# A fused trunk layer on eight cores: another way for w_in and for part of w_down to reach SBUF as bf16

## The diff under test

`w_in` no longer goes through GpSimd's casting DMA. SyncE's queue loads its six column groups as f32 into places that other buffers use later (`win_f`), and GpSimd copies the first four of each group's eight row blocks to bf16, VectorE the last four. The memory tokens' norm and the state rows of the convolution move behind the whole projection of tile 0. GpSimd issues the first five of the `w_up` casts behind the last of its copies and the rest in tiles 1 and 2. Of `w_down`, only 10 of the 22 row blocks are still cast to `dn_d`; the other 12, in six pairs (0, 3, 7, 8, 9, 10), are loaded by GpSimd's queue with the cast straight to their places in `wdn`, at about the points where SyncE's queue loaded them from `dn_d`. The decode tile's projection ends with u, where it ended with v. Cut to its core:

```diff
+        win_cols = {'q': (256, 768), 'f': (768, 1280), 'g': (1792, 2304), 'u': (0, 256), 'v': (1280, 1792), 'qx': (2304, 2560)}
+        win_at = {'q': 163648, 'f': 180032, 'g': 196416, 'u': 98112, 'v': 171840, 'qx': 114496}
+        win_f = {c: Region(nc, win_at[c], win_at[c] + 32 * (b - a))("win_f_" + c, [128, 8, b - a]) for c, (a, b) in win_cols.items()}
...
-        d_wu = sig('d_wu', 16); d_win = [sig('d_win%d' % i, 16) for i in range(5)]
+        d_win = {c: sig('d_win_' + c, 16) for c in win_cols}; wc_dve, wc_pool = sig('wc_dve'), sig('wc_pool')
...
-            pe.wait_ge(d_win[0](0))
+            pe.wait_ge(wc_dve('q')); pe.wait_ge(wc_pool('q'))
...
-            pe.wait_ge(d_win[4](0))
-            if t == 0:
-                pe_start(rotation)
+            pe.wait_ge(wc_dve('qx')); pe.wait_ge(wc_pool('qx'))
             for j in (18, 19):
                 pe_in(t, j, rotation)
             if t == 0:
+                pe_start(rotation)
                 pe_memory(rotation)
...
-                else:
-                    act_sq('mem', 0, s)
             for j in (14, 15, 16, 17):
                 act_in(t, j)
             act_ln(t, 0)
             act_ln(t, 1)
-            if t == 0:
-                act_rs('mem', 0, 0, 2)
-                for s in range(2):
-                    act_scale('mem', 0, s)
...
+                for s in range(2):
+                    act_sq('mem', 0, s)
+                act_rs('mem', 0, 0, 2)
+                for s in range(2):
+                    act_scale('mem', 0, s)
                 act_sq('n1', 4, 0)
...
+        def dve_win(c):
+
+            a, b = win_cols[c]
+            dve.wait_ge(d_win[c](0))
+            dve.e.tensor_copy(out=win[:, 4:8, a:b], in_=win_f[c][:, 4:8, :]).then_inc(wc_dve.tick(c), 1)
...
+            if t == 0:
+                dve_win('v')
             for h in range(4):
                 dve_gain(t, h)
+            if t == 0:
+                dve_win('qx')
+                dve.wait_ge(wc_pool('v'))
...
+                if s == 1:
+                    dve_win('q')
+            dve_win('f')
...
+            dve_win('g')
+            dve_win('u')
...
-                a, b = 6 * (n - 13), min(22, 6 * (n - 12))
+                a, b = ((2, 6), (8, 14))[n - 13]
...
+        def pool_dn(i):
+
+            pool.e.dma_start(out=wdn[:, 2 * i:2 * i + 2, :], in_=w_dn.rearrange("(k p) n -> p k n", p=128)[:, 2 * i:2 * i + 2, :]).then_inc(d_dn[dn_batch[i]].tick(i), 16)
+
+        def pool_win(c):
+
+            a, b = win_cols[c]
+            pool.wait_ge(d_win[c](0))
+            pool.e.tensor_copy(out=win[:, 0:4, a:b], in_=win_f[c][:, 0:4, :]).then_inc(wc_pool.tick(c), 1)
+
         def pool_program():
             pool.e.memset(wbd[:], 0.0).then_inc(wbd_zero.tick(0), 1)
-            pool.wait_ge(d_x0[0](0))
-            for i, (a, b) in enumerate(((256, 768), (768, 1280), (1792, 2304), (1280, 1792), (2304, 2560))):
-                if i == 3:
-                    pool.e.dma_start(out=win[:, :, 0:256], in_=cols(w_in, 0, 256)).then_inc(d_wu.tick(0), 16)
-                pool.e.dma_start(out=win[:, :, a:b], in_=cols(w_in, a, b)).then_inc(d_win[i].tick(0), 16)
+            for c in ('q', 'f', 'g', 'u'):
+                pool_win(c)
             pool.e.dma_start(out=wkv[:], in_=cols(w_kv, 0, 512)).then_inc(d_wkv.tick(0), 16)
             pool.wait_ge(wbd_zero(0))
             for gi in range(4):
                 c, o = gi // 2, (gi % 2) * 64
                 pool.e.dma_start(out=wbd[o:o + 64, c, o:o + 64], in_=pool_w[gi, :, :]).then_inc(d_wkv.tick(1 + gi), 16)
+            pool_win('v')
+            pool_win('qx')
+            for n in range(5):
+                pool_cast(n)
             pool.wait_ge(ah_T(1))
             pool.e.dma_start(out=wout[:], in_=w_out.rearrange("(k p) n -> p k n", p=128)).then_inc(d_wout.tick(0), 16)
-            for t in range(3):
+            for t in range(1, 3):
                 for s in range(4):
                     pool.wait_ge(hb_set('n1', t, s))
                     k = 4 * t + s
-                    for n in range(17 * k // 12, 17 * (k + 1) // 12):
+                    for n in range(15 * k // 12, 15 * (k + 1) // 12):
...
+                if k == 11:
+                    pool.wait_ge(decay_set(4, 3))
+                    pool_dn(0)
+                    pool.wait_ge(hb_set('n2', 0, 3)); pool.wait_ge(x1_out[0](3, 3)); pool.wait_ge(av_mm(5))
+                    pool_dn(7)
+                    pool_dn(8)
...
+            pool.wait_ge(so_mm(15)); pool.wait_ge(s0b_set(15, 'e'))
+            pool_dn(3)
+            for i in range(12, 16):
+                pool.wait_ge(d_ohs[i % 4](i))
+            pool_dn(9)
+            pool_dn(10)
...
-            sp.wait_ge(d_win[2](0))
-            sp.e.dma_start(out=cst_tok[:], in_=sconv[:, :]).then_inc(d_sc.tick(0), 16)
+            for c in win_cols:
+                if c == 'v':
+
+                    for done in (wc_dve, wc_pool):
+                        sp.wait_ge(done('q')); sp.wait_ge(done('f'))
+                sp.e.dma_start(out=win_f[c][:], in_=cols(w_in, *win_cols[c])).then_inc(d_win[c].tick(0), 16)
             for s in range(2):
                 sp.e.dma_start(out=xmem[s][:], in_=mem[s * 128:(s + 1) * 128, :]).then_inc(d_mem.tick(s), 16)
-            sp.e.dma_start(out=xr[0][:], in_=rows_of(x_tok, 4, 0)).then_inc(d_xr[0].tick('n1', 4, 0), 16)
+            sp.e.dma_start(out=cst_tok[:], in_=sconv[:, :]).then_inc(d_sc.tick(0), 16)
             sp_xn(*ahead[0][0])
             sp_xn(*ahead[0][1])
+            sp.e.dma_start(out=xr[0][:], in_=rows_of(x_tok, 4, 0)).then_inc(d_xr[0].tick('n1', 4, 0), 16)
...
-                if i == 11:
-                    sp.wait_ge(hb_set('n2', 0, 3)); sp.wait_ge(x1_out[0](3, 3)); sp.wait_ge(av_mm(5))
-                    sp_dn(7)
-                    sp_dn(8)
-                if i == 8:
-                    sp.wait_ge(decay_set(4, 3))
-                    sp_dn(0)
...
-            sp.wait_ge(so_mm(15))
-            sp_dn(3)
-            for i in range(12, 16):
-                sp.wait_ge(d_ohs[i % 4](i))
-            sp_dn(9)
-            sp_dn(10)
```

More of the change, by code:

```diff
@@ L198, in program @@
         S0b = [Q("S0b%d" % i, [128, 4, 128], BF16) for i in range(2)]; s_kA2 = Q("s_kA2", [128, 4, 128], BF16); vblk = [Q("vblk%d" % i, [128, 4, 128], BF16) for i in range(2)]
+        Q.at = max(Q.at, 77632 + 20480)
         s_GS = Q("s_GS", [128, 4, 128]); s_osq = Q("s_osq", [128, 512], BF16); s_mixT = Q("s_mixT", [128, 8, 128], BF16)
@@ L246, in program @@
         dn_batch = {7: 0, 8: 0, 0: 1, 3: 2, 9: 2, 10: 2, 1: 3, 2: 3, 4: 3, 5: 4, 6: 4}; dn_full = [8, 0, 10, 4, 6]
-        d_xn = [sig('d_xn%d' % i, 16) for i in range(2)]; d_x0 = [sig('d_x0%d' % i, 16) for i in range(2)]; d_mem = sig('d_mem', 16); d_xr = [sig('d_xr%d' % i, 16) for i in range(4)]
+        d_xn = [sig('d_xn%d' % i, 16) for i in range(2)]; d_mem = sig('d_mem', 16); d_xr = [sig('d_xr%d' % i, 16) for i in range(4)]; d_x0 = d_xr[1:3]
         x1_out = [sig('x1_out%d' % i, 16) for i in range(4)]
@@ L343, in pe_in_tile @@
                     pe_onorm(t - 1, 3)
-            pe.wait_ge(d_win[1](0))
+            pe.wait_ge(wc_dve('f')); pe.wait_ge(wc_pool('f'))
             for j in (6, 7, 8, 9):
@@ L349, in pe_in_tile @@
                 pe_pool(t - 1, 1, rotation)
-            pe.wait_ge(d_win[2](0))
+            pe.wait_ge(wc_dve('g')); pe.wait_ge(wc_pool('g'))
             for j in (14, 15, 16, 17):
                 pe_in(t, j, rotation)
-            pe.wait_ge(d_wu(0))
+            pe.wait_ge(wc_dve('u')); pe.wait_ge(wc_pool('u'))
             for j in (0, 1):
                 pe_in(t, j, rotation)
-            pe.wait_ge(d_win[3](0))
+            pe.wait_ge(wc_dve('v')); pe.wait_ge(wc_pool('v'))
             for s in range(4):
@@ L383, in pe_in_sample @@
             pe.wait_ge(hT_set('n1', 4, 0))
-            for group, j0, n in (('q', 2, 4), ('f', 6, 4), ('g', 14, 4), ('u', 0, 2), ('qx', 18, 2)):
-                p = mix_banks.take(pe, ('in', 4, group), in_set(4, group))
+            for group, j0, n in (('q', 2, 4), ('f', 6, 4), ('g', 14, 4), ('qx', 18, 2), ('v', 10, 4), ('u', 0, 2)):
+                p = mix_banks.take(pe, ('in', 4, group), vtk_set(4, 0) if group == 'v' else in_set(4, group))
+                if group == 'v':
+                    for kk in range(8):
+                        ins = pe.e.matmul(p[:, :], lhsT=hTs[:, kk, :], rhs=win[:, kk, 1280:1792], start=(kk == 0), stop=(kk == 7))
+                    ins.then_inc(v_mm.tick(4, 0), 1)
+                    continue
                 for j in range(j0, j0 + n):
@@ L391, in pe_in_sample @@
                     pe_onorm(3, 3)
[L392 to L395, removed]
             for c in range(2):
@@ L779, in act_sq @@
             squares = sqj
-            if n >= norm_no[('n2', 4, 0)]:
+            if n < 4 or n >= norm_no[('n2', 4, 0)]:
                 squares = hbs[n % 2]
                 act_hb_free(n)
-            elif n:
+            else:
```

(29 more changed lines are left out.)

## What the kernel has to compute

```python
h = rmsnorm(x, ln1_g)
proj = h @ w_in                                   # (.., 1024) @ (1024, 2560)
u, q, fp, i, g, qx = jnp.split(proj, SPLITS, axis=-1)
o_pool, new_pool = pool_mixer(u, pool_hist, pos0, pool_w, pool_scale)
o_hgrn, new_S = hgrn2_mixer(q, fp, i, g, S0, lb, onorm_g)
o_x = cross_attn(qx, mem_k, mem_v)                # decode: keys and values come from a cache
x = x + jnp.concatenate([o_pool, o_hgrn, o_x], axis=-1) @ w_out
h = rmsnorm(x, ln2_g)
ab = h @ w_up                                     # (1024, 5632)
a, b = ab[..., :D_FF], ab[..., D_FF:]
...                                               # causal depthwise conv of width 3 over a
x = x + (jax.nn.gelu(conv) * b) @ w_down          # (2816, 1024)
```

## Baseline

| | before |
|---|---|
| time, median of 3 runs | 954.54 us (953.91 to 959.82) |
| the profiled execution | 960.43 us |
| span of the profiled core, slowest of 8 | 959.4 us (the eight: 926.0 to 959.4) |
| TensorE busy | 805.2 us (84%) |
| VectorE, ScalarE, GpSimd busy | 526.1, 450.6, 84.3 us |
| GpSimd's DMA queue (software_dynamic) | 38.31 MB, 31.4% of the 16 DMA engines' span |
| SyncE's DMA queue (hardware_dynamic) | 78.43 MB, 27.2% |
| 1024 KB of `w_in`, issue to landing (median of 4) | 20.7 us |
| `v_d` cast, 2048 KB, issue to landing | 87.3 us |
| `dn_d` casts, 1536 KB (3) and 1024 KB (1), issue to landing | 129.9 and 166.0 us |
| `sb_wup` loads, 1024 KB, issue to landing (median of 9 up to 480 us) | 45.2 us |
| one tile of the first stage, from tile 1 on | 64 us |

### Profiler output for the unedited kernel

One profiled execution on the slowest core, in us unless ns is written; L12 is line 12 of the kernel. 1 busy time (PEld: TensorE's weight loads), 2 busy tenths in 40 slices (PEclk: granted clock), 3 DMA queues, 4 the chain that ended last, 5 costly groups with the idle time before them and its releaser, 6 DMA issues.

```text
span 959.4 us, 14394 instructions; the slowest of 8 cores (926.0 to 959.4 us)
## 1 busy us (share of the span) xinstructions
PE 805.2 (84%) x4728; PEld 403.3 (42%) x4812; DVE 526.1 (55%) x963; ACT 450.6 (47%) x740; POOL 84.3 (9%) x109
## 2 busy tenths in 40 slices
PE   2966699998999613388879999999999999998996
PEld 1433344444446301144433444444444444444652
DVE  3044766867778410176655256663566635665453
ACT  5178687687687200244335534651345514332351
POOL 3005020101001000145320000000000000000000
PEclk9978899999999866699999999999999999999998
DMA  8989999999999999558686450101401013000012
GB/s 161 179 152 149 162 173 144 202 147 170 190 145 158 165 147 249 194 161 242 149 253 222 128 174 24 44 1 44 165 11 45 1 66 110 1 1 2 2 67 103
DMA packets 74105, 117.66 MB, mean 123 GB/s; under 512 B 3927, under 2 KB 51686, under 8 KB 72592
## 3 DMA queue, kind: packets, MB, share of 16 engines
q0 software_dynamic: 45184, 38.31, 31.4%
q1 hardware_dynamic: 28848, 78.43, 27.2%
HBM read 123.19 MB, written 44.95 MB: 175 GB/s over the span
## 4 chain that ended last, share of the span: by engine, by line
PE 69%; DMA 9%; ACT 6%; another core or an unknown queue 5%; DVE 5%; issue 5%; POOL 0%; SPq 0%; DVEq 0%; ACTq 0%; POOLq 0%
PE ps L726 16%; PE ps L689 15%; PE ps L693 13%; PE ps L331 9%; PE ps L488 5%; DMA sb_win<-w_in 2%; PE ps L360 2%; PE ps L706 2%; DMA sb_S0f<-shgrn 2%; DMA x_d<-sb_xk 1%; DMA sb_xr<-mem 1%; PE ps L325 1%; DVE sb_hT L1145 1%; DMA sb_x<-x_tok 1%
## 5 line engine op out<-in xcount | busy, mean ns | idle before, releaser
L689 PE MATMUL ps<-sb_hT,sb_wup 128*128 128x512 bf16 x683 | 171.0, 392 | 33.2 <-DMA sb_wup<-up_d 29.5
L1050 ACT ACTIVATE sb_cbuf<-ps,sb_prm 128x512 f32<-128x512 f32 x88 | 68.3, 776 | 226.7 <-PE ps L689 126.1
L693 PE MATMUL ps<-sb_hT,sb_wup 128*128 128x512 bf16 x691 | 167.2, 383 | 0.7
L726 PE MATMUL ps<-sb_wdn,sb_mT 128*128 128x512 bf16 x685 | 152.0, 379 | 1.8 <-DMA sb_wdn<-dn_d 0.7
L331 PE MATMUL ps<-sb_hT,sb_win 128*128 128x512 bf16 x497 | 114.3, 385 | 8.7 <-DVE sb_hT L1145 4.5
L689 PEld LDWEIGHTS ps<-sb_hT,sb_wup 128*128 128x128 bf16 x704 | 69.4, 100 | 115.8 <-issue 40.7
L693 PEld LDWEIGHTS ps<-sb_hT,sb_wup 128*128 128x128 bf16 x704 | 69.5, 99 | 86.3 <-issue 5.9
L726 PEld LDWEIGHTS ps<-sb_wdn,sb_mT 128*128 128x128 bf16 x704 | 68.3, 98 | 80.3 <-issue 1.6
L331 PEld LDWEIGHTS ps<-sb_hT,sb_win 128*128 128x128 bf16 x512 | 50.4, 99 | 69.7 <-issue 12.0
L1465 DVE SCALAR_TENSOR_TENSOR sb_cbuf<-ps,sb_prm,sb_cbuf 128x510 f32<-128x510 f32 x88 | 65.8, 748 | 9.2
L1510 DVE TENSOR_TENSOR sb_xd<-ps,sb_xd 128x512 f32<-128x512 f32 x34 | 23.5, 691 | 85.2 <-PE ps L726 85.2
(11 more groups left out here) (245 smaller groups left out, 988.6 us busy)
## 6 DMA issues: line engine op xcount, KB each, us to landing
up_d<-w_up POOLq DMA_DIRECT2D x22, 512.0 KB, 76.3
sb_wup<-up_d SPq DMA_DIRECT2D x11, 1024.0 KB, 44.9
sb_xd<-x_d SPq DMA_DIRECT2D x17, 512.0 KB, 3.8
y_tok<-sb_xd SPq DMA_DIRECT2D x17, 512.0 KB, 2.8
sb_xn<-x_tok SPq DMA_DIRECT2D x15, 512.0 KB, 12.1
sb_xr<-x_tok SPq DMA_DIRECT2D x14, 512.0 KB, 15.2
x_d<-sb_xr SPq DMA_DIRECT2D x13, 512.0 KB, 11.0
sb_xm<-x_d SPq DMA_DIRECT2D x12, 512.0 KB, 4.3
```

The lines of the kernel that those rows point to most:

```text
L689: ins = pe.e.matmul(pa[:, :], lhsT=wup[:, r, kk, o:o + 128], rhs=hT[:, kk, :], start=(kk == 0), stop=(kk == 7))
L693: ins = pe.e.matmul(pb[:, :], lhsT=wup[:, r, kk, 256 + o:256 + o + 128], rhs=hT[:, kk, :], start=(kk == 0), stop=(kk == 7))
L726: ins = pe.e.matmul(p[:, :], lhsT=m, rhs=wdn[:, kk, c * 512:(c + 1) * 512], start=(kk == 0), stop=(kk == 21))
L1050: act.e.activation(out=cbuf[j % 3][:], in_=banks.of('a', t, j)[:, :], func=AF.Identity, scale=cw(2, j), bias=cb(j)).then_inc(c_id.tick(t, ...
```

## Timing with the edit

Faster: a run takes 3.5% less time than it did.

The kernel takes 920.19 us (median of 4 runs, 919.71 to 926.41) where the kernel before takes 954.22 us in the same session (953.8 to 959.82): ratio 0.9645, 95% interval 0.9599 to 0.9691, so 34 us less. The profiled execution's slowest core spans 925.4 us and its eight cores 911.5 to 925.4, where they were spread from 926.0 to 959.4; the mean of the eight went from 945.5 to 916.7 us, 29 us less. The remaining 5 us come from the cores having drawn together. In some executions the cores of one die, or some of them, show a lower granted clock than the others and the time is longer: ratios, intervals and the times of single executions leave them out.

What follows compares the result with a forecast made beforehand. The prediction took TensorE to be bounded by transfers at the turn from the first stage to the FFN. Its terms, keys 22 + w_up 17 + clock 7 - w_in 3 - pairs 8, gave 35 us less: 920 us, range 895 to 948.

Steps and rivals of the forecast that it cites:

- Which stretch pays: At the turn from first stage to FFN, TensorE was said to be bounded by transfers, busy 26 of 70 us.
- The state: Before the decode tile: with twelve of 22 w_down blocks' casts gone, state and keys land 46 us earlier, near 343 us.
- The wait for w_up: At the first w_up block: 17 of the 29.5 us wait go, as the last rows' store, reload and norm remain.
- The wait for the keys: At the first decode keys: TensorE's whole wait of 22 us goes.
- The clock: Between 350 and 420 us: a denser TensorE gets a higher clock, 26 us at 0.66 could be 17, so 5 to 9 us.
- w_in as f32: In the first stage: twice the bytes, first tile perhaps 5 us later, perhaps as much regained; 3 us lost in the sum.
- The direct w_down pairs: At the first down product: the pairs come late, behind the state pieces, and may hold it for some 8 us.
- The mechanism: In GpSimd's queue: w_down casts of some 84 us stand ahead of state and key loads and cause both TensorE waits.

## Afterwards

### Why the prediction was right in time, and wrong in several of its terms

The main cause of the outcome: in the first stage the 16 DMA engines are the resource that runs out. They are full until the casts have drained (to some 384 us before and 347 us after), and the loads that the FFN and the decode tile begin with land only then. The change takes the casts of 12 w_down blocks out of this stretch and begins the w_up casts 15 us earlier (at 57 instead of 72 us), in a stretch where the engines had stood idle. With the 12 casts put back and their results unused the kernel took 954.1 us, as before (952.2 us on that chip); with the earlier casts alone, the kernel before took 939.7 instead of 955.9 us.

Starts given here are averages over the eight cores of one execution.

- Which stretch pays, the turn from the first stage to the FFN: right. Before, TensorE waited 29.5 us for the first w_up block and 22.1 us for the first keys on the slowest core. After, the first w_up product starts 26.6 us earlier (367.9 to 341.3 us), and the way from there to the keys is 15.5 us shorter (21.3 to 5.8 us).
- The state, forecast to be there 46 us earlier once the casts of 12 w_down blocks are gone: right. With the w_down part of the change alone, its first copy ran 44.5 us earlier (335.5 instead of 380.0 us); with the whole change at 328.4 us, and at 367.6 us with the 12 casts put back.
- The wait for w_up, taken for 17 of its 29.5 us because the last rows' norms were thought to come next: undersized. 26.6 us came, and on the cores 0 and 2 only 2.7 and 2.4 us of wait are left.
- The wait for the keys, taken for 22 us: oversized, because it was the slowest core's. Three others waited as long (19.7 to 23.2 us), three 8.5 to 11.5 us and one not at all, and the mean gain was 15.5 us. The two errors cancel: 39 us forecast, 42.1 us measured.
- The clock, taken for 5 to 9 us: this step misread its row. The granted clock between 350 and 420 us did rise from 0.66 to 0.91, but before it was lowest where TensorE stood still: from 350 to 370 us it was 0.50, the lower of its two levels (1.2 GHz), with 2.1 us of busy time. From the keys to the decode out-product only 2.2 us are won (108.0 to 105.8 us). Some of what the clock gave may also lie in the two terms above.
- w_in as f32, taken for 5 us of loss with perhaps as much regained elsewhere, and put at 3 us of loss in the sum: this step missed what mattered. The later start of tile 1 is there but small (114.6 to 116.5 us). What it missed is that the w_up casts begin at 57 instead of 72 us, although the engines' idle stretch stood in the trace before (a DMA share of 0.42 from 64 to 68 us and 0.01 from 68 to 72 us). Filling that stretch, with w_in's old way kept and the casts issued from 21 us on, is worth 16 us. The new way of w_in has no gain of its own: with all of the w_in part, early casts included, the kernel took 13 us less than before, with the early casts and w_in's old way 16 us less.
- The direct w_down pairs, taken for 8 us: undersized. The first w_down stretch went from 43.4 to 56.8 us, which is 13.4 us, and two kernels on one chip that differ mainly in these pairs took 954.1 and 938.7 us, which is 15.4 us.
- The mechanism, casts that stand ahead of state and keys in one queue: only partly right. 6 MB of plain copies on another queue, ahead of nothing, delayed the first state copy by 62 us (339 to 401 us on the slowest cores) and the kernel to 974.2 us. And the w_up blocks, on a queue that holds no casts, took 39.8 to 45.9 us to land with the 12 casts put back and 17.2 to 27.3 us without (the first two, on the eight cores). Moving state and keys to a queue of their own, with the casts left in, brought no time (948.6 us, where before took 945.6 us), but ScalarE issued them later. So the amount of DMA work is shown to cost; what the place in the queue costs stays open.

By these terms the second FFN tile should start 26.6 + 15.5 + 2.2 - 13.4 = 30.9 us earlier, and it does (551.1 to 520.2 us); as all of them are differences between such starts, this is bookkeeping and proves nothing. The spans of the eight cores became 29 us shorter on average, and 34 us is the gain of the slowest core. The forecast sum of 35 us came near it by luck. It had 9.6 us too little for w_up, against 6.5, 4.8 and 5.4 us too much hope for the keys, the clock and the pairs, it charged 3 us for w_in, which has no difference of its own here, and it was made from one core's waits. What the earlier casts bring is inside the first two terms, and the forecast credited both to the w_down casts.

The gains of the parts don't simply add. In the profiled executions the mean span is 945.5 us before, 918.5 with the w_down part alone and 916.7 with both, so the earlier casts add little to the average core once the w_down casts are gone. The time is that of the slowest core, and there they add more: the medians are 930.3 and 920.2 us, and the ratios to the kernel before 0.9771 and 0.9645, each on a chip of its own.

### What to carry to other kernels

Where the DMA engines are full for a third of the kernel, count their work like that of any engine. Here the casts of 12 blocks, an estimated 29 us of all engines by the price below, delayed the first w_up product by 22.5 us (341.3 to 363.8 us), on a queue that they don't stand in. So look for what can be moved out of the full stretch, and for slices in which the DMA share falls to nothing ahead of a backlog, and ask what the next issue waited for. Don't count on a change of queue alone: the one that was tried brought no time. And price a late transfer that a product waits for by how long it takes to land, since nothing else hides it. When a term is read from a wait, read it on all cores: the slowest core's 22.1 us stood for a mean gain of 15.5 us.

### What the runs showed of the hardware that was not expected

- Casting DMA costs more than plain DMA for its bytes. From 75 to 400 us of the kernel before, GpSimd's queue wrote 24.79 MB in 69.3% of the 16 engines' time and SyncE's 31.43 MB in 33.9%, which is 9.1 and 3.5 us of all engines per MB (0.693 and 0.339 of 325 us). The packets on GpSimd's queue were also smaller (35,319 against 8,840 packets), and the two causes weren't separated. A w_down pair of 512 KB landed in 18.2 us when loaded with the cast and in 9.7 us from the bf16 copy (medians of the kernel after, up to 480 us).

```profile
q0 software_dynamic: 35319, 24.79, 69.3%
q1 hardware_dynamic: 8840, 31.43, 33.9%
```

- Four loads of 256 KB were issued by GpSimd in 3.02 us, and by ScalarE in 20.05 us, both while the DMA engines were full (a share of 1.02 and 0.99). During that time ScalarE did nothing else (a gap of 19.58 us before its next instruction).
- The copies of w_in were cheap: a 128x2048 f32 to bf16 copy took 2.95 us on GpSimd and 1.23 us on VectorE, side by side.
